# The last residual, norm and output of a one-core decoder step, rebuilt chunk by chunk

### What is the reference?

```python
def _rmsnorm(x, g):
    x32 = x.astype(jnp.float32)
    y = x32 * lax.rsqrt(jnp.mean(x32 * x32, axis=-1, keepdims=True) + EPS)
    return y.astype(x.dtype) * g

def _moe(h, w_router, b_router, w_gu, w_down):
    ...
    out = jnp.zeros_like(h)
    for e in range(N_EXPERTS):
        out = out + combine[..., e:e + 1] * _swiglu(h, w_gu[e], w_down[e])
    return out

def _trunk(x, c, q_pos0, caches, p):
    ...
        x = x + g2 * f
    y = _rmsnorm(x, p['g_norm_final'])
```

### Which lines change?

Everything after the last expert tile is rebuilt.

- The last expert's shares move out of `experts` into `close`, which is called only where a further round follows. VectorE adds `yacc` (without the last expert) into `xT` once its part of the last tiles is done.
- The last expert's result is scaled into `yF` in fp32, one half by ScalarE and one by VectorE. Each chunk is one fp32 product with `DT`, which VectorE multiplies by the gate and adds into `xT` straight from PSUM.
- ScalarE squares each chunk, and GpSimd adds the squares of the prompt tokens up over the chunks. The final gain is applied to the chunks (`xgT`) by VectorE and ScalarE, and TensorE transposes them, before the deviation is known.
- The sum of squares is taken with the tokens on the partitions, so that root and reciprocal work on one value per token. The copy from PSUM to `outN` multiplies by it, one half of the features on VectorE and one on ScalarE.
- SP issues three stores, one for each group of tokens, in place of GpSimd's two.

Left out below are the new semaphores and two places in the attention layer in which one semaphore's second count takes the place of another semaphore.

```diff
@@ -203,6 +203,9 @@
         outN = out_ctx.enter_context(nc.sbuf_tensor("outN", [128, 3, D], F32))
+        xgT = out_ctx.enter_context(nc.sbuf_tensor("xgT", [128, DC, NTOK], F32))
+        sqT = out_ctx.enter_context(nc.sbuf_tensor("sqT", [128, DC, NTOK], F32))
+        yF = out_ctx.enter_context(nc.sbuf_tensor("yF", [128, 2, 512], F32))
         out_ctx.close()
...
@@ -288,6 +291,9 @@
         warm = small[:, 60:61]
+        lastT = siluM[:, 0:256].rearrange("p (c b t) -> p c b t", c=8, t=NT)
+        sqsum = siluM[:, 256:512]
+        lastsd = small[:, 48:51]
         lgT = actM[0:8, 0, 0:NTOK]
...
@@ -554,6 +564,19 @@
 
+        def last_x(c):
+
+            return 4 * DC + c + 1 + c // 4
+
+        def last_sample(h):
+            return 4 * DC + 5 * (h + 1)
+
+        def last_scaled(c):
+            return 4 * DC + c // 2 + 1 + c // 4
+
+        def last_scaled_sample(h):
+            return 4 * DC + 3 * (h + 1)
+
         block = ctx.enter_context(nc.Block())
...
@@ -612,6 +635,11 @@
                     experts(2)
+            for t, (t0, m) in enumerate(TOK):
+                sp.wait_ge(s_rows_hi, 6 + t + 1)
+                sp.wait_ge(s_rows_taken, 6 + t + 1)
+                dst = O[0][0, t0:t0 + m, :] if t < 2 else O[1].rearrange("b t d -> (b t) d")
+                sp.dma_start(dst, outN[0:m, t, :]).then_inc(s_out_stored, 16)
 
...
@@ -659,10 +687,12 @@
             g.sem_inc(s_tail_stored, 1)
-            g.wait_ge(s_final_rows, 6)
-            g.dma_start(O[0][0].rearrange("(t p) d -> p t d", p=128), outN[:, 0:2, :]).then_inc(s_stored, 16)
-            g.dma_start(O[1].rearrange("b t d -> (b t) d"), outN[0:32, 2, :]).then_inc(s_stored, 16)
-            n += 2
+            for c in range(1, DC):
+                g.wait_ge(s_sq_ready, 4 * DC + c + 1)
+                if c > 1:
+                    g.wait_ge(s_last_sum, c - 1)
+                g.tensor_tensor(sqsum, sqT[:, 0, 0:SEQ] if c == 1 else sqsum, sqT[:, c, 0:SEQ], ALU.add).then_inc(s_last_sum, 1)
+            g.wait_ge(s_out_stored, 16 * 3)
             g.wait_ge(s_stored, 16 * n)
...
@@ -956,6 +986,9 @@
                                          ACT.Copy).then_inc(s_eactT_hi, 1)
+
+            def close(rnd):
+                B = (NE + 1) * rnd
                 a.wait_ge(s_tile_done, (NE * rnd + NE) * (2 * TILES_E) + 2 * SPLIT_AT_M)
...
@@ -965,10 +998,44 @@
             with a.If(c > SLOTS_E):
+                close(0)
                 experts(1)
                 with a.If(c > SLOTS_E * 2):
+                    close(1)
                     experts(2)
-            norm(4)
+
+            a.activation(warm, C("eps"), ACT.Sqrt)
+            a.wait_ge(s_last_y, 1)
+            a.activation(yF[:, 0, :], ps[:, 6, :], ACT.Identity, scale=slotw).then_inc(s_last_y_act, 1)
+
+            def sample_squares(h):
+                a.wait_ge(s_x_ready, last_sample(h))
+                a.activation(sqT[:, 4 * h:4 * h + 4, SEQ:], xT[:, 4 * h:4 * h + 4, SEQ:], ACT.Square).then_inc(s_last_square_s, 1)
+
+            for c in range(DC):
+                a.wait_ge(s_x_ready, last_x(c))
+                a.activation(sqT[:, c, 0:SEQ], xT[:, c, 0:SEQ], ACT.Square).then_inc(s_sq_ready, 1)
+                if c % 2 == 1:
+                    a.activation(xgT[:, c, 0:SEQ], xT[:, c, 0:SEQ], ACT.Identity, scale=g_finT[:, c:c + 1]
+                                 ).then_inc(s_last_scaled, 1)
+                if c == 4:
+                    sample_squares(0)
+            sample_squares(1)
+
+            def last_rows(t):
+                m = TOK[t][1]
+                a.wait_ge(s_rstd_ready, 5 + t // 2)
+                a.wait_ge(s_rows_done, 6 + (3, 4, 6)[t])
+                a.activation(outN[0:m, t, 512:1024], ps[0:m, (2, 3, 5)[t], :], ACT.Identity, scale=lastsd[0:m, t:t + 1]
+                             ).then_inc(s_rows_hi, 1)
+
+            a.wait_ge(s_ss_done, 5)
+            a.activation(lastsd[:, 0:2], ps[:, 6, 0:2], ACT.Sqrt, bias=C("eps"), scale=1.0 / D).then_inc(s_std_ready, 1)
+            last_rows(0)
+            a.wait_ge(s_ss_done, 6)
+            a.activation(lastsd[0:32, 2:3], ps[0:32, 7, 0:1], ACT.Sqrt, bias=C("eps", 32), scale=1.0 / D).then_inc(s_std_ready, 1)
+            last_rows(1)
+            last_rows(2)
 
...
@@ -1661,30 +1728,71 @@
                                             actTh[:, 4 * j:4 * j + 4, :].bitcast(F32), ALU.subtract).then_inc(s_eactT_lo, 1)
+                v.wait_ge(s_share_added, 8 * (B + NE))
+
+            def close(rnd):
+                B = (NE + 1) * rnd
                 y_lo(B + NE, 0)
                 for c in range(DC):
                     if c == 4:
                         y_lo(B + NE, 1)
                     add_share(B + NE, c)
-                v.wait_ge(s_share_added, 8 * (B + NE + 1))
-
-            experts(0)
+
             v.wait_ge(s_count_ready, 1)
             c_ = v.value_load(cnti[0:1, 0:1], min_val=0, max_val=NTOK)
+            experts(0)
             with v.If(c_ > SLOTS_E):
+                close(0)
                 experts(1)
                 with v.If(c_ > SLOTS_E * 2):
+                    close(1)
                     experts(2)
-            residual(1, 5, lambda c: yacc[:, c, :])
-            norm(4)
+
+            def last_prompt(c, src):
+                return v.scalar_tensor_tensor(out=xT[:, c, 0:SEQ], in0=src, scalar=modT[:, 1, 5, c, 0:1],
+                                              in1=xT[:, c, 0:SEQ], op0=ALU.mult, op1=ALU.add)
+
+            def last_sample_part(cs, src):
+                w = lastT[:, cs]
+                x_ = xT[:, cs, SEQ:].rearrange("p c (b t) -> p c b t", t=NT)
+                g_ = modT[:, 1, 5, cs, 1:9].unsqueeze(3).to_broadcast([128, cs.stop - cs.start, NB, NT])
+                link(v.tensor_tensor(w, src.rearrange("p c (b t) -> p c b t", t=NT), g_, ALU.mult))
+                return v.tensor_tensor(x_, x_, w, ALU.add)
+
             for c in range(DC):
-                ins = v.tensor_scalar(nT[:, c, :], nT[:, c, :], g_finT[:, c:c + 1], None, ALU.mult)
-            ins.then_inc(s_final_ready, 1)
-            for i in range(6):
-                v.wait_ge(s_rows_done, 6 + i + 1)
-                t, h = i // 2, i % 2
+                last_prompt(c, yacc[:, c, 0:SEQ])
+            link(last_sample_part(slice(0, DC), yacc[:, :, SEQ:]))
+            v.wait_ge(s_last_y, 1)
+            v.tensor_scalar(yF[:, 1, :], ps[:, 7, :], slotw, None, ALU.mult).then_inc(s_last_y_dve, 1)
+            for c in range(DC):
+                v.wait_ge(s_last_share, c + 1)
+                last_prompt(c, ps[:, c, 0:SEQ]).then_inc(s_x_ready, 1)
+                if c % 2 == 1:
+                    v.wait_ge(s_x_ready, last_x(c - 1))
+                    v.tensor_scalar(xgT[:, c - 1, 0:SEQ], xT[:, c - 1, 0:SEQ], g_finT[:, c - 1:c], None, ALU.mult
+                                    ).then_inc(s_xhat_ready, 1)
+                if c % 4 == 3:
+                    h, cs = c // 4, slice(c - 3, c + 1)
+                    last_sample_part(cs, ps[:, cs, SEQ:NTOK]).then_inc(s_x_ready, 1)
+                    v.wait_ge(s_x_ready, last_sample(h))
+                    v.tensor_tensor(xgT[:, cs, SEQ:], xT[:, cs, SEQ:], g_finT[:, cs].unsqueeze(2).to_broadcast([128, 4, 32]),
+                                    ALU.mult).then_inc(s_xhat_ready, 1)
+
+            def last_rows(t):
                 m = TOK[t][1]
-                v.tensor_copy(outN[0:m, t, 512 * h:512 * h + 512], ps[0:m, i, :]).then_inc(s_final_rows, 1)
+                v.wait_ge(s_rows_done, 6 + (1, 2, 5)[t])
+                v.tensor_scalar(outN[0:m, t, 0:512], ps[0:m, (0, 1, 4)[t], :], lastsd[0:m, t:t + 1], None, ALU.mult
+                                ).then_inc(s_rows_taken, 1)
+
+            v.wait_ge(s_std_ready, 5)
+            v.reciprocal(lastsd[:, 0:2], lastsd[:, 0:2]).then_inc(s_rstd_ready, 1)
+            v.wait_ge(s_rstd_ready, 5)
+            last_rows(0)
+            v.wait_ge(s_std_ready, 6)
+            v.reciprocal(lastsd[0:32, 2:3], lastsd[0:32, 2:3]).then_inc(s_rstd_ready, 1)
+            last_rows(1)
+            v.wait_ge(s_rstd_ready, 6)
+            last_rows(2)
 
...
@@ -2310,6 +2418,10 @@
                             ins.then_inc(s_tile_done, 1)
+                pe.wait_ge(s_tile_done, (NE * rnd + NE) * (2 * TILES_E) + 2 * SPLIT_AT_M)
+
+            def close(rnd):
+                B = (NE + 1) * rnd
                 for c in range(DC):
...
@@ -2317,12 +2429,44 @@
             with pe.If(c_ > SLOTS_E):
+                close(0)
                 experts(1)
                 with pe.If(c_ > SLOTS_E * 2):
+                    close(1)
                     experts(2)
-            norm(4)
-            pe.wait_ge(s_final_ready, 1)
-            to_tokens(nT)
+            pe.sem_inc(s_last_y, 1)
+            for c in range(DC):
+                if c == 0:
+                    pe.wait_ge(s_last_y_act, 1)
+                if c == 4:
+                    pe.wait_ge(s_last_y_dve, 1)
```

(47 more changed lines are left out.)

### What did one profiled run look like?

How to read it: one execution, slowest core, us unless ns; L and a number is a source line. 1 busy time by engine, 2 the same in 40 slices (tenths; PEclk the granted TensorE clock), 3 DMA queues, 4 the chain that set the end, 5 groups by cost and what they waited for, 6 DMA issues and landing times.

```text
span 2110.8 us, 31339 instructions
## 1 busy us (share of the span) xinstructions
PE 1950.1 (92%) x10712; PEld 1573.7 (75%) x10712; DVE 1557.6 (74%) x2085; ACT 1188.1 (56%) x1350; POOL 35.8 (2%) x65
## 2 busy tenths in 40 slices
PE   5888899897689999989799999999999999999994
PEld 3555566655569999989478888888888888888883
DVE  6767744596545544457699898989989898998984
ACT  3555522343223333343387777777878777787771
POOL 0000000100200000000000000000000000000000
PEclk9999999799999999999799999999999999999996
DMA  9889823202865555434199999999999999999960
GB/s 296 295 298 316 290 93 101 93 1 73 265 203 195 204 200 209 159 124 154 36 330 358 348 348 348 344 352 358 363 343 344 347 362 347 355 356 344 352 260 24
DMA packets 259702, 537.62 MB, mean 255 GB/s; under 512 B 14861, under 2 KB 51957, under 8 KB 259351
## 3 DMA queue, kind: packets, MB, share of 16 engines
q1 hardware_dynamic: 253906, 516.14, 69.6%
q0 software_dynamic: 3504, 17.64, 2.5%
q10 hardware_dynamic: 2196, 2.61, 0.4%
HBM read 533.32 MB, written 11.35 MB: 258 GB/s over the span
## 4 chain that ended last, share of the span: by engine, by line
PE 81%; DVE 8%; SPq 3%; issue 2%; ACT 2%; DMA 1%; POOL 0%; DVEq 0%; ACTq 0%; PEldq 0%
PE ps L2310 15%; PE ps L2274 10%; PE ps L2276 9%; PE ps L2275 9%; PE ps L1695 8%; PE ps L2097 5%; PE ps L2099 5%; PE ps L2098 5%; SPq L579 2%; PE ps L2222 2%; PE ps L1837 1%; PE ps L1839 1%; PE ps L1838 1%; PE ps L2258 1%; DMA ring<-in_w_ada 1%
## 5 line engine op out<-in xcount | busy, mean ns | idle before, releaser
L1635 DVE TENSOR_TENSOR wlo<-ring,whi 128x1024 fp32r<-128x1024 f32 x672 | 800.2, 1223 | 77.5 <-ACT whi L936 46.6
L936 ACT ACTIVATE whi<-ring 128x1024 fp32r<-128x1024 f32 x672 | 711.6, 1063 | 217.2 <-PE ps L2276 129.6
L2274 PE MATMUL ps<-whi,XTh 128*128 128x512 f32 x896 | 355.0, 396 | 3.0 <-DVE wlo L1635 3.0
L2276 PE MATMUL ps<-whi,XTl 128*128 128x512 f32 x896 | 350.3, 391 | 0.0
L2275 PE MATMUL ps<-wlo,XTh 128*128 128x512 f32 x896 | 349.9, 391 | 0.0
L1432 DVE TENSOR_TENSOR flo<-ring,fhi 128x2048 fp32r<-128x2048 f32 x42 | 96.3, 2293 | 134.9 <-ACT fhi L703 134.9
L2276 PEld LDWEIGHTS ps<-whi,XTl 128*128 128x128 f32 x896 | 168.6, 188 | 36.5
L2274 PEld LDWEIGHTS ps<-whi,XTh 128*128 128x128 f32 x896 | 168.6, 188 | 35.9 <-issue 3.4
L2275 PEld LDWEIGHTS ps<-wlo,XTh 128*128 128x128 f32 x896 | 168.8, 188 | 32.1
L703 ACT ACTIVATE fhi<-ring 128x2048 fp32r<-128x2048 f32 x42 | 80.5, 1916 | 164.0 <-PE ps L2099 163.3
L986 DVE TENSOR_TENSOR alo<-ring,ahi 128x2048 fp32r<-128x2048 f32 x48 | 109.3, 2279 | 53.4 <-ACT ahi L696 53.3
(11 more groups left out here) (377 smaller groups left out, 3166.9 us busy)
## 6 DMA issues: line engine op xcount, KB each, us to landing
ring<-in_w_moe_gu SPq DMA_DIRECT2D x224, 1024.0 KB, 7.0
ring<-in_w_moe_down SPq DMA_DIRECT2D x112, 1024.0 KB, 7.1
ring<-in_w_ada SPq DMA_DIRECT2D x48, 1024.0 KB, 8.5
ring<-in_w_ff_gu SPq DMA_DIRECT2D x28, 1024.0 KB, 5.2
ring<-in_cache_cmp_kv SPq DMA_DIRECT2D x128, 128.0 KB, 3.2
ring<-in_w_ff_down SPq DMA_DIRECT2D x14, 1024.0 KB, 5.1
ring<-in_cache_sel_kv SPq DMA_DIRECT2D x96, 128.0 KB, 2.4
ring<-in_w_conv_in SPq DMA_DIRECT2D x12, 1024.0 KB, 5.1
```

Source lines behind the costliest of these rows:

```text
L936: a.activation(whi[:, i % SPLIT, c0:c0 + HALF], ring[:, (T_MOE + i) % RING, c0:c0 + HALF], ACT.Copy).then_inc(s_split_hi, 1)
L1635: v.tensor_tensor(wlo[:, i % SPLIT, c0:c0 + HALF], ring[:, (T_MOE + i) % RING, c0:c0 + HALF], whi[:, i % SPLIT, c0:c0 + HALF].bitcast(F32) ...
L2274: pe.matmul(out, XTh[:, kc, :], hi, start=kc == 0, stop=False)
L2276: ins = pe.matmul(out, XTl[:, kc, :], hi, start=False, stop=kc == 7)
```

### How fast was the old version?

| what | before |
| --- | --- |
| time, median of 3 runs | 2116.44 us (2110.83 to 2118.74) |
| span of the profiled execution | 2110.8 us |
| own time of that execution | 2110.83 us |
| TensorE matmul, busy | 1950.1 us (92%) |
| VectorE, busy | 1557.6 us (74%) |
| ScalarE, busy | 1188.1 us (56%) |
| GpSimd, busy | 35.8 us (2%) |
| mean granted TensorE clock | 0.966 of full speed |

### What happened to the run time?

The kernel now needs 1.0% less time.

| what | before | after |
| --- | --- | --- |
| time, median, runs on the same chip | 2114.53 us (2109.02 to 2123.77, 9 runs) | 2094.16 us (2086.33 to 2105.72, 9 runs) |
| ratio to before | 1 | 0.990 (95% interval 0.9882 to 0.9918) |
| span of the profiled execution | 2110.8 us | 2089.2 us |
| end of the last expert product | 2063.24 us | 2061.73 us |
| from there to the end of the span (the tail) | 47.6 us | 27.5 us |

The kernel is faster by 1.0%, 20.4 us by the medians. In the two traces 20.1 us of that lie behind the last expert product; the other 1.5 us of the difference of the spans lie ahead of it. Where the last expert product ends differs from execution to execution, even of one kernel: over the profiled executions of this study it ends between 2061.1 and 2074.2 us.

What follows compares the result with a forecast made beforehand. The prediction took the chain of waits behind the last expert product as the bound: from 2063.24 us its terms reach 2078.8, and store and end bring 2088.5, so 22.3 us off 2116.44 give 2094 us, range 2085 to 2104 (8 in 10).

Steps and rivals of the forecast that it cites:

- That nothing else ends last: Behind the last expert product, one chain of waits with no weight stream beside it; what leaves it comes off the end.
- The size: Whole kernel: the end falls near 2088.5 us, about 22.3 us go, and 2116.44 becomes about 2094 us.
- The branch, put at 2.9 us: Behind the last expert product: TensorE itself pays the branch for further rounds, about 2.9 us, where VectorE paid 2.86.
- The first share, put at 0.53 us: After the scaling into yF: the first fp32 share takes about 0.53 us, the price of a product of that width.
- VectorE setting the pace behind it: Behind the first fp32 share: VectorE's passes set the pace, ending near 2074.2 us.
- The passes on VectorE, put at 6.8 us: Behind the first share: eight residual passes at 0.48, 3.8 us; four gain passes and two sample groups, 3.0 us.
- GpSimd's additions, put at 1.5 us behind VectorE: Adding up squares over the chunks: GpSimd's last additions end 1.5 us behind VectorE, a figure no row prices.
- the strongest way to the other side: GpSimd's seven serial additions, at 4.5 us each, end near 2100; kernel at about 2118 us; no separate chance given.
- Sums, root and reciprocal, put at 0.7 us: Final norm, behind GpSimd's last additions: sums, root and reciprocal take 0.7 us together.
- evictions with waits, put at 2.4: Copies from PSUM to outN: three rounds of evictions at 0.69, 2.1 us, and waits at 0.3, ending at 2078.8 us.
- Store and end, put at 9.7 us: Behind the last eviction: the store takes at most 4.2 us from issue to landing, and 5.5 us behind it stay.

### Why the prediction came true, and where its terms were off

The main cause of the gain is that the chain behind the last expert product lost 20.1 us, from 47.6 to 27.5 us, because steps that stood one behind another on it were taken off it or laid beside each other. The norm and the output give the larger part: with them alone new, and the old shares and residual put back, the kernel took 2103.05 us against 2114.72 (ratio 0.995), and the tail was 35.8 us, 11.8 below the old one. With the new shares and residual alone, and the old norm and output, it took 2106.23 us (ratio 0.9958), and the tail was 39.7 us, 7.9 below. Together that is 19.7 of the 20.1 us, so the two parts hardly overlap.

- **That nothing else ends last.** The forecast read from the chain that no weight stream runs beside the tail, so that what leaves the chain leaves the end. That held: the median fell by 20.4 us where the tail fell by 20.1, so this step was right.
- **The size.** The forecast took 22.3 us off and came to 2094; measured were 20.4 off and 2094.16 us. The time agrees that closely partly by luck: the kernel before had a median of 2114.53 us in the runs beside it, 1.9 below the figure that the forecast started from. As a chain, the tail was forecast at 25.2 us and is 27.5: the terms that were too small lacked 4.7 us together, and those that were too large, GpSimd's additions and the end, gave 2.4 back. That they cancelled so far was luck too.
- **The branch, put at 2.9 us.** The forecast let TensorE pay what VectorE had paid. It took 4.0 (2061.73 to 2065.72), 3.82 of them in TensorE's queue. In this stretch an instruction load of 0.02 MB lands near 2063.2, and no engine but VectorE (0.10 us) has work. The Trainium skill, Runtime: NRT & Kernel Launch, section Instruction fetch mechanics, says that a taken branch to a target outside the window already fetched forces a fetch before execution goes on; the trace agrees as far as the load in that stretch goes, and with the branch left out no such load is seen there. TensorE went on some 2.4 us behind the load, so that the fetch is the whole of the pause is not shown.
- **The first share, put at 0.53 us, and VectorE setting the pace behind it.** This is the step that was most off. The 0.53 misread its row: 528 ns is the mean of 16 records that eight products left, two to a product, in a stretch with a granted clock of 0.73 on average; the eight filled 5.7 us, 0.72 each. Behind the branch TensorE's granted clock is 0.50 (1.2 GHz), the first residual pass starts 1.37 us after the first share begins, the next three follow 0.96 us apart, and VectorE waits for the shares, not they for it (2.4 us of waiting). The trace before had shown the half clock: its shares ran at 0.50 from 2066 to 2074 us. With the branch and the code behind it left out the clock stayed at 1.00 through the shares, the eight took 4.1 us in place of 6.7, the tail was 22.4 us in place of 27.5, and the kernel took 2086.43 us (ratio 0.9864).
- **The passes on VectorE, put at 6.8 us (eight residual passes, 3.8, and the gain and sample passes, 3.0).** From the first residual pass to the end of the last gain pass it took 8.8 (2067.83 to 2076.62): the waits for shares, and gain and sample passes that were stretched beside GpSimd, as shown below.
- **GpSimd's additions, put at 1.5 us behind VectorE, and the strongest way to the other side, that each takes 4.5 us.** No row of the kernel before prices either figure. They take 0.72 to 0.90 us each, seven of them, and the last ends 0.7 us behind VectorE's last pass (2077.34 against 2076.62). The danger was real in kind, since the last four are on the chain, but not in size.
- **Sums, root and reciprocal, put at 0.7 us, and evictions with waits, put at 2.4.** They took 1.2 and 2.6.
- **Store and end, put at 9.7 us.** The forecast used GpSimd's 4.2 us to landing as a bound, with 5.5 behind it. From the last eviction to the end it took 8.0. With the stores given back to GpSimd this stretch was 9.7 us. This covered part of what the other terms had too little of.

### What carries over to other kernels?

Where the last stage of a kernel has no stream beside it, its chain of waits can be costed step by step: work moved ahead of the value that it seemed to need (here transposes and gain ahead of the deviation), or folded into an eviction that happens anyway, comes off the end; here 20.1 us of the tail became 20.4 of the median. Price each product at the clock that TensorE will have there, which is read from the granted clock of the stretch and from whether the engine has just stood still: the shares began at 0.50 behind a pause of 4.73 us and at 1.00 behind one of 0.86. And count the records of a product before a mean is taken for its price. A branch that is hidden while its engine waits for another, as TensorE's was in the kernel before, becomes a cost of its own once that wait is gone.

### What did the runs show of the hardware that had not been expected?

- **A branch of nearly four microseconds, with half the clock behind it.** The jump over the code of two more rounds, which these inputs never run, cost 3.6 to 3.8 us in TensorE's queue in the executions that have it there (3.82, 3.60 and 3.58), and the shares behind it started at a granted clock of 0.50. With the branch and that code left out they ran at 1.00. The pause and the clock together were worth 5.1 us of the tail (27.5 less 22.4), 3.9 of them the pause. The branch is not the only way to the half clock: the kernel before ran its shares at 0.50 with the branch behind them, and without the branch the clock was 0.50 again in the sums.
- **VectorE and GpSimd slow each other down over operands in SBUF.** The timeline of VectorE in the kernel after (start, length, operation, tiles and shapes), with the same gain pass over 128 columns twice (L1778) and three of the four gain passes over 256 columns (L1772):

```profile
2071.11 0.53 DVE L1772 TENSOR_SCALAR xgT<-xT,rowsT 128x256 f32<-128x256 f32 x1
...
2072.63 0.29 DVE L1778 TENSOR_TENSOR xgT<-xT,rowsT 128x128 f32<-128x128 f32 x1
...
2073.63 0.34 DVE L1772 TENSOR_SCALAR xgT<-xT,rowsT 128x256 f32<-128x256 f32 x1
...
2074.68 0.34 DVE L1772 TENSOR_SCALAR xgT<-xT,rowsT 128x256 f32<-128x256 f32 x1
...
2075.79 0.83 DVE L1778 TENSOR_TENSOR xgT<-xT,rowsT 128x128 f32<-128x128 f32 x1
```

and GpSimd's part of the same timeline:

```profile
2070.76 0.73 POOL L694 TENSOR_TENSOR siluM<-siluM,sqT 128x256 f32<-128x256 f32 x1 [0.23 <-ACT sqT L1017]
2071.72 0.73 POOL L694 TENSOR_TENSOR siluM<-siluM,sqT 128x256 f32<-128x256 f32 x1 [0.23 <-ACT sqT L1017]
2073.85 3.49 POOL L694 TENSOR_TENSOR siluM<-siluM,sqT 128x256 f32<-128x256 f32 x4 [1.40 <-ACT sqT L1017]
```

The pass L1778 takes 0.29 us while GpSimd is idle (2072.45 to 2073.85) and 0.83 us beside an addition that had just begun (2075.75). L1772 takes 0.34 us when it overlaps an addition by 0.12 us only, and 0.53 us beside one that had begun 0.35 us earlier. The third L1772 began at 2074.68, just ahead of the addition of 2074.72: it kept its 0.34 us, and that addition took 0.90 in place of 0.73. So in these rows it is the one that begins later that pays. The residual pass, one of whose two large operands comes from PSUM, is 0.48 us throughout. With the old shares put back the same pass reads both from SBUF, and two of them took 0.87 us while GpSimd was idle (2084.10 to 2085.49) and 1.83 us beside additions:

```profile
2084.49 0.87 DVE L1753 SCALAR_TENSOR_TENSOR xT<-hT,modT,xT 128x256 f32<-128x256 f32 x2
...
2085.54 1.83 DVE L1753 SCALAR_TENSOR_TENSOR xT<-hT,modT,xT 128x256 f32<-128x256 f32 x2
```

The Trainium skill, SBUF — State Buffer, section Who interferes with whom, says that a VectorE instruction with two SBUF inputs, or in a two-port mode, contends with a GpSimd instruction that reads SBUF, and that one with at most one SBUF input, outside those modes, does not. The trace agrees for L1778 (0.29 and 0.83 us) and for the residual pass in both its forms; in which mode L1772 runs, with one tensor as its input, no row shows. No run here measured what the contention costs the whole tail.
- **The branch's 5.1 us are smaller than the spread of the rest.** In the first profiled execution of the kernel without the branch 8.7 of its 12.5 us delay had gathered by 376 us, long before the end that this document is about; over four executions it had the lowest median of the study. Nine executions of the kernel after alone lay between 2086.33 and 2105.72 us. A single span says little about a change of 5 us here; the tail within one trace does.
